# Squares on ScalarE, keys beside the first values, and a later state update in an eight-core decoder trunk

## The edit

It has three parts, made together.

1. ScalarE squares every `x` and `mem` unit (`square(n)`), each into its own quarter of `square_space`. VectorE adds them (`add_squares(n)`), 1024 columns at a time and then once 512. GpSimd does neither any more.
2. The stream brings `w_v`, `x`, `w_k` in turn. A `w_k` unit is now a quarter of the contraction for all four heads instead of one head, so each of its 128 partition rows is fetched in four pieces of 1 KB instead of one of 4 KB. `first_panels()` grows two value tiles and three key panels of block 0 together; value tiles 2 and 3 and key panel 3 follow.
3. In block b the state update of block b-1 moves back: `turn_keys(b-1, 0)` comes after three value tiles, and the last two `add_state` after `keys(b, 0)`. `update_state` moves behind `key_panel(b, 0)`, `weigh` behind `key_panel(b, 1)`, `newton(b+1)` behind `key_panel(b, 2)`, `sum_squares(b+1)` into `keys(b, 3)`. Values get 8 slots and gates two sets. ScalarE changes its table two times more in each block.

```diff
-    STREAM += [("w_v", kk), ("x", kk)]
-STREAM += [("w_k", j) for j in range(4)] + [("x", j) for j in range(4, 16)] + [("mem", 0), ("mem", 1)]
+    STREAM += [("w_v", kk), ("x", kk), ("w_k", kk)]
+STREAM += [("x", j) for j in range(4, 16)] + [("mem", 0), ("mem", 1)]
...
-        VN = BT + 1
+        VN = 2 * BT
+        v_slot = lambda n: (n - BT // 2) % VN
...
-        v_bank = lambda n: (2, 4, 0, 2)[n] if n < BT else VB + 2 * (n % 2)
+        v_bank = lambda n: VB + 2 * (n % 2)
+        k_bank = lambda n: M0 if n == 2 else KB + n % 2
...
+                source = t[name][:, :, at].rearrange("h p n -> p h n") if name == "w_k" else t[name][j]
+                sp.dma_start(parts(n)[0], source).then_inc(ld[n % RAW], 16)
...
-            for n, unit in enumerate(SQUARED):
...
-                    nc.gpsimd.tensor_tensor(summands, data, data, ALU.mult).then_inc(squared, 1)
...
-                    ins = nc.gpsimd.tensor_tensor(sq_sum[:, 0:size], other, part, ALU.add)
...
+            def first_panels():
+                for kk in range(4):
+                    for k in (2 * kk, 2 * kk + 1):
+                        pe.wait_ge(first_lo, 2) if k == 0 else ready(AT["x", kk])
+                        for i in range(2):
+                            ins = value_step(0, i, k)
...
+                    ready(AT["w_k", kk])
+                    if kk == 3:
+                        sum_squares(0)
+                    for k in (2 * kk, 2 * kk + 1):
+                        for h in range(3):
+                            ins = three(ps[:, k_bank(h)], panel_w(K_SLOT + h, k),
...
+            first_panels()
+            spread_rs(0)
+            values(0, 2)
+            values(0, 3)
+            keys(0, 3)
+            for b in range(1, BLOCKS):
+                values(b, 0)
+                if b == 1:
+                    sum_squares(1)
                 else:
+                    spread_rs(b)
+                    turn_columns(b - 1)
+                values(b, 1)
+                values(b, 2)
+                if b == 1:
+                    turn_gates(0)
+                turn_keys(b - 1, 0)
+                turn_keys(b - 1, 1)
+                values(b, 3)
+                if b == 1:
+                    spread_rs(1)
+                    turn_columns(0)
+                add_state(b - 1, 0, BT)
+                turn_keys(b - 1, 2)
+                add_state(b - 1, 1, BT)
+                turn_keys(b - 1, 3)
                 keys(b, 0)
+                add_state(b - 1, 2, BT)
+                add_state(b - 1, 3, BT)
+                keys(b, 1)
                 turn_gates(b)
                 keys(b, 2)
                 keys(b, 3)
...
+            def square(n):
+                group, j = divmod(SQUARED.index(STREAM[n]), 4)
+                if group and j == 0:
+                    act.wait_ge(ss_done, group)
+                nc.scalar.activation(square_space[:, j], raw[:, n % RAW, 0:UNIT], ACT.Square).then_inc(squared, 1)
...
+            def add_squares(n):
...
+                own.after(nc.vector.tensor_tensor(total, total, square_space[:, j], ALU.add))
```

More of the change, by code:

```diff
@@ L152, in slot @@
         def slot(s, low):
+            if s < V_SLOT:
+                return w_slots[:, s, low]
+            if s < X_SLOT:
+                return v_slots[:, s - V_SLOT, low]
             if s < SPARE_SLOT:
-                return split[:, s, low]
+                return x_slots[:, s - X_SLOT, low]
             return spare_slots[:, s - SPARE_SLOT, low] if s < LATE_SLOT else late_slots[:, s - LATE_SLOT, low]
-        turned = sb("turned", [P, 2, KT, OWN], FR)
+        with nc.sbuf_tensor("turned", [P, 2, KT, OWN], FR) as turned:
+            pass
+        square_space = sb("square_space", [P, 4, UNIT])
         u = sb("u", [P, HALO + BLK])
@@ L225, in program @@
         normed_out = row_bufs
[L226 to L227 removed]
+        x_probs = [squares, rows[:]]
         ps = es.enter_context(nc.psum_tensor("ps", [P, 8, BANK], F32))
@@ L281, in program, with parts @@
         WQ_BANK = M0, M1, 2, 3
-        v_bank = lambda n: (2, 4, 0, 2)[n] if n < BT else VB + 2 * (n % 2)
+        v_bank = lambda n: VB + 2 * (n % 2)
+        k_bank = lambda n: M0 if n == 2 else KB + n % 2
+        ss_bank = lambda n: (M1, KB, M0, M0, M0)[n]
+        def parts(n):
+            name, j = STREAM[n]
+            data = raw[:, n % RAW, 0:width(n)]
+            if name == "w_k":
+                at = slice(2 * j * P, 2 * (j + 1) * P)
+                return data.rearrange("p (h n) -> p h n", h=HEADS), [w_slots[:, :, low, at] for low in range(2)]
+            return data, [slot(slot_of(n), low)[:, 0:width(n)] for low in range(2)]
         RX_BANK = 0, M0
@@ L1005, in _, with soft_gates @@
             first_units()
-            advance(3)
-            nc.scalar.activation(first_squares[0], raw[:, 1, 0:UNIT], ACT.Square).then_inc(squared, 1)
-            advance(9)
+            square(1)
+            advance(12)
             guess(0)
-            advance(block_target(0, 0))
-            for b in range(BLOCKS):
-                for i in range(BT):
-                    keep_values(b, i)
-                    if b == 0 and i == BT - 1:
-                        spread_out(0)
-                    advance(block_target(b, i))
+            keep_values(0, 0)
+            spread_out(0)
+            keep_values(0, 1)
+            advance(13)
+            act.preload_act_table(ACT.Silu)
+            silu_panel(0)
+            advance(14)
+            keep_values(0, 2)
+            advance(15)
+            silu_panel(1)
+            advance(16)
+            keep_values(0, 3)
+            silu_panel(2)
+            act.preload_act_table_set(LOG_EXP)
+            guess(1)
+            def soft_gates(b):
                 act.wait_ge(mag_ready, b + 1)
@@ L1032, in _ @@
                 act.preload_act_table(ACT.Silu)
-                for h in range(HEADS):
+                for h in range(2, HEADS):
                     if b == LAST:
@@ L1219, in advance @@
                         continue
-                    hi, lo = (slot(slot_of(n), a) for a in range(2))
+                    data, (hi, lo) = parts(n)
                     if scaled(n):
@@ L1276, in log_gates @@
                 dve.wait_ge(v_out, BT * (b + 1))
-                own.after(nc.vector.tensor_tensor(gates[:], gates[:], bias[:].unsqueeze(1).to_broadcast([P, BT, 2 * HEADS]),
+                own.after(nc.vector.tensor_tensor(gates, gates, bias[:].unsqueeze(1).to_broadcast([P, BT, 2 * HEADS]),
                                                   ALU.add))
```

252 lines of the change are left out of this document (126 added, 126 removed).

## The program it belongs to

```python
h = rmsnorm(x, g_mix_pre)             # 2048 x 1024
proj = h @ w_in                       # pool | q | k | v | o | gates
k = silu(causal_depthwise_conv(proj[k columns], conv_qk))   # 4 taps
v = proj[v columns]; gates = proj[gate columns] + b_gate
# mLSTM: per head, over the sequence, stabilised
C_new = decay * C + sum_j wk_j * outer(k_j, v_j)
h_out = (A @ v + w_inter * q @ C) / max(|den|, exp(-m))
# then: pool mixer, output projection, x += rmsnorm(...)
# then: cross-attention into 256 memory rows, then SwiGLU (D_FF 2816)
```

## Where the time went without the edit

| | |
|---|---|
| median of 3 runs | 663.3 us (662.5 to 664.9) |
| span of the profiled execution, slowest core (core 6) | 661.2 us |
| spans of the other seven | 652.8 to 658.6 us |
| TensorE busy | 599.7 us (91%) |
| VectorE, ScalarE, GpSimd busy | 454.7, 270.7, 124.3 us |
| stage 1 (to the end of `keys(3, 3)`) | 0 to 261.07 us |

### Profiler output for the unedited kernel

The page is one execution under the profiler, slowest core; times in us unless marked ns, Lnnn a source line. Parts: engine busy times, 40 slices in busy tenths (PEclk is TensorE's granted clock), DMA queues, the critical chain, the costliest instruction groups (busy, mean ns, idle before and its releaser), DMA issues.

```text
span 661.2 us, 9888 instructions; the slowest of 8 cores (652.8 to 661.2 us)
## 1 busy us (share of the span) xinstructions
PE 599.7 (91%) x3916; PEld 545.1 (82%) x3916; DVE 454.7 (69%) x680; ACT 270.7 (41%) x476; POOL 124.3 (19%) x89
## 2 busy tenths in 40 slices
PE   4887979949998999799989999699899999999996
PEld 4775969749977988787978998587899999999995
DVE  3689962884385349989698879646776666666664
ACT  5451233203222313334746545534654444444443
POOL 2685721361031001421161104000000000000000
PEclk9996979969998999989999999989799999999998
DMA  6741201100100112313955763822366655655521
GB/s 169 223 154 32 64 12 54 63 0 34 64 33 33 64 33 64 112 65 126 274 173 147 230 198 101 231 95 72 107 222 209 207 190 187 188 176 194 184 94 63
DMA packets 23053, 81.72 MB, mean 124 GB/s; under 512 B 2720, under 2 KB 2720, under 8 KB 23008
## 3 DMA queue, kind: packets, MB, share of 16 engines
q1 hardware_dynamic: 21600, 76.59, 36.2%
q0 software_dynamic: 1264, 4.46, 2.3%
q10 hardware_dynamic: 144, 0.05, 0.0%
HBM read 80.04 MB, written 1.05 MB: 123 GB/s over the span
## 4 chain that ended last, share of the span: by engine, by line
PE 52%; DVE 32%; DMA 6%; ACT 5%; issue 3%; SPq 0%; DVEq 0%; ACTq 0%
PE ps L456 13%; PE ps L458 13%; PE ps L457 13%; DVE conv L1333 7%; PE ps L467 5%; PE ps L468 5%; DVE split L1229 5%; DVE late_slots L1224 2%; DVE conv L1331 2%; PE ps L535 2%; ACT split L942 1%; DMA raw<-in_w_v 1%; DVE split L1224 1%; DVE u L1344 1%; DMA raw<-in_wo 1%
## 5 line engine op out<-in xcount | busy, mean ns | idle before, releaser
L1229 DVE TENSOR_TENSOR split<-raw,split 128x1024 fp32r<-128x1024 f32 (+1 forms) x111 | 137.0, 1262 | 63.1 <-ACT split L942 63.0
L942 ACT ACTIVATE split<-raw 128x1024 fp32r<-128x1024 f32 (+1 forms) x117 | 119.0, 1049 | 16.3 <-DMA raw<-in_wo 8.8
L456 PE MATMUL ps<-turned,split 128*128 128x256 f32 x416 | 117.5, 282 | 0.8 <-DVE turned L1525 0.8
L458 PE MATMUL ps<-turned,split 128*128 128x256 f32 x416 | 117.6, 283 | 0.0
L457 PE MATMUL ps<-turned,split 128*128 128x256 f32 x416 | 117.5, 282 | 0.0
L456 PEld LDWEIGHTS ps<-turned,split 128*128 128x128 f32 x416 | 79.5, 191 | 1.9 <-issue 1.1
L457 PEld LDWEIGHTS ps<-turned,split 128*128 128x128 f32 x416 | 79.5, 191 | 0.9
L458 PEld LDWEIGHTS ps<-turned,split 128*128 128x128 f32 x416 | 80.1, 192 | 0.0
L1333 DVE SCALAR_TENSOR_TENSOR conv<-u,columns,conv 128x512 f32<-128x512 f32 (+1 forms) x60 | 54.9, 915 | 2.1
L467 PE MATMUL ps<-split,late_slots 128*128 128x264 f32 x192 | 49.5, 297 | 0.8 <-ACT gates L990 0.8
L456 PE MATMUL ps<-late_slots,split 128*128 128x512 f32 (+2 forms) x128 | 46.2, 361 | 3.3 <-DVE u L1378 3.0
(11 more groups left out here) (275 smaller groups left out, 1298.0 us busy)
## 6 DMA issues: line engine op xcount, KB each, us to landing
raw<-in_w_gate SPq DMA_DIRECT2D x22, 512.0 KB, 3.4
raw<-in_w_up SPq DMA_DIRECT2D x22, 512.0 KB, 4.4
raw<-in_w_down SPq DMA_DIRECT2D x22, 512.0 KB, 3.8
raw<-in_x SPq DMA_DIRECT2D x15, 512.0 KB, 3.8
raw<-in_wk SPq DMA_DIRECT2D x8, 512.0 KB, 3.5
raw<-in_w_out SPq DMA_DIRECT2D x8, 512.0 KB, 5.9
raw<-in_wq SPq DMA_DIRECT2D x8, 512.0 KB, 4.2
raw<-in_wv SPq DMA_DIRECT2D x8, 512.0 KB, 5.2
```

The costliest lines, as they stand in the source:

```text
L456: nc.tensor.matmul(out, w[0], x[0], start=start, stop=False)
L458: return nc.tensor.matmul(out, w[1], x[0], start=False, stop=stop)
L942: ins = nc.scalar.activation(hi[:, 0:width(n)], raw[:, n % RAW, 0:width(n)], ACT.Copy)
L1229: ins = nc.vector.tensor_tensor(lo[:, w], raw[:, n % RAW, w], hi[:, w].bitcast(F32), ALU.subtract)
```

## On the chip

Faster: a run takes 2.5% less time than it did.

| | before | after |
|---|---|---|
| median of the runs, us | 662.89 (658.69 to 664.88, 4 runs) | 646.27 (646.11 to 649.04, 4 runs) |
| span of the profiled core, us | 661.2 | 644.1 |
| median span of the eight cores, us | 656.1 | 640.2 |
| `keys(3, 3)` over, profiled core, us | 261.07 | 241.3 |
| the same, median of the eight cores, us | 259.0 | 237.8 |

The ratio is 0.9751, with a 95% interval of 0.9703 to 0.98: faster by 16.6 us, where 17.7 were forecast. The windows of the changed kernel stand first; the columns are those of the earlier trace rows.

The account below looks back on a forecast made before the run. TensorE was taken to pace both stages; stage 1's idle and lower-clock time falls from 39.8 to 21.6 us, 18.2 less; minus 0.5 gives 17.7, so the median goes from 663.3 to 645.6 us, range 638.5 to 653.

Parts of the forecast that it names:

- The first panels: Start of block 0: early gaps of 2.1 and 0.3 us, then TensorE sets the pace, ending at 40.9 us before clock loss.
- Wait of 4.6 us for ScalarE's copy: Block 1, value tile 2: TensorE waits 4.6 us for a PSUM pair ScalarE has not yet copied out.
- the added 1 us: First panels: 1 us allowed for the lower clock, since the early gaps fall where it still runs low.
- Wait of 6.6 us for weighed keys: Block 1, key panel 0: TensorE waits 6.6 us because VectorE splits and adds x before weighing keys 2 and 3.
- The lower clock behind them: Block 1, after its two long waits: TensorE at the lower clock loses 2.6 us per wait.
- Blocks 2 and 3: Later blocks of stage 1: some 54.8 us each, with only 0.9 us of turning and weighing bare in each.
- The load-bound rival: First panels: w_k loads 1.5 us longer, or cores slowing each other, end them 4 to 6 us later; about 651, chance 0.16.
- the slower one: First panels: 1 KB pieces paid by the piece, each w_k load 8.6 us more; 673 us, chance 0.04.
- the table loads: Rival, chain to block 1's value tile 2: unseen cost with two ScalarE table loads, 1.4 us for both; 647, chance 0.03.
- Stage 2 keeps its work and moves as a whole: Stage 2: claimed as long as before, so stage 1's gain passes to the total time.
- the split on GpSimd that the forecast took off at 0.5 us: End of stage 1: one split on GpSimd may fall on VectorE's last convolution, taking 0.5 us off the gain.
- the largest term: Stage 1's 8.5 and 3.4 us waits for the scale costed at zero, newton steps coming earlier, covered by one value tile.

Follow-up runs that it names:

- e8: The changed kernel with key weights stored in DRAM by quarter, 4 KB in one piece per partition instead of four of 1 KB; 653.55 us, ratio 0.9805.
- e2: The changed kernel with ScalarE's copy of block 1's first value tile moved ahead of block 0's last SiLU panel and its table loads; 648.23 us, ratio 0.9514.
- e3: The changed kernel with VectorE's weighing of block 0's key tiles 2 and 3 moved ahead of x splits and adds; 654.62 us, no ratio.
- e1: The kernel before with only the first part: ScalarE squares, VectorE adds, GpSimd does neither, old order kept; 648.91 us, ratio 0.9582.
- e6: The changed kernel with squares and adds put back on GpSimd (ScalarE squares the first four x panels), new order kept; 669.88 us, ratio 1.0107.
- e4: The changed kernel with both the early ScalarE copy (e2) and the early VectorE weighing (e3); 646.68 us, no ratio.
- e11: The kernel of e4 again, unchanged, timed beside the kernel before; 637.77 us, ratio 0.9557.
- e7: The kernel of e1 with VectorE's halves of block 1's last two x panels and their adds moved earlier; 643.37 us, ratio 0.968.
- e9: The kernel of e1 with GpSimd doing 12 multiplications and 32 additions on its own data that nobody waits for; 675.45 us, ratio 1.0171.

## Looking back

### Why the prediction was right, and where not

The time is within 0.7 us of the forecast, 646.27 against 645.6, and on the profiled core, the slowest, the chain can be followed link by link: span 644.1 against 643.5. Part of that is luck, as the last two points say.

- **The first panels** ended at 42.3 us on the profiled core, against 41.9, with gaps of 2.8 and 0.4 us (forecast 2.1 and 0.3). The other seven cores have no such gap beyond 0.3 us and ended at 39.0 to 40.4. The 1 KB pieces cost nothing (e8).
- **Wait of 4.6 us for ScalarE's copy**: 4.61 us, ended at 77.5, forecast 77.1 with the added 1 us. e2 shows that its cause was the one named: the convolution, the SiLU and the table load ahead of it.
- **Wait of 6.6 us for weighed keys**: 1.07 and 4.82 us, 5.9 in all, ended at 103.4, forecast 103.7 with the added 1 us. e3 shows the cause.
- **The lower clock behind them**: 2.1 us (tile 2 took 7.97 to the start of the next work, against 5.84) and 2.8 (8.42 against 5.62), forecast 2.6 each.
- **Blocks 2 and 3** 54.85 and 54.6 us, forecast 54.8, with one wait of 0.9 each.
- **The load-bound rival and the slower one** did not come about. The rival's premise did: `w_k` loads took 5.6 to 6.8 us by core against 4.0 to 4.9 before, about the 1.5 us more that it named, and on four cores over the 6 us given as a sign of being wrong, yet TensorE didn't wait for them for more than 0.4 us. Of the table loads, the copy starts 0.01 us behind the end of the load, as in the earlier trace rows.
- **"Stage 2 keeps its work and moves as a whole" was wrong.** From the end of the keys to the end of own panel 1 it was 7.9 us before and is 12.6 after: the wait of 2.2 us for the memory's scale, with own panel 1 at a clock of 0.59 (4.69 us; 3.1 before) and small groups at the same low clock. The cause is the split on GpSimd that the forecast took off at 0.5 us: it holds the convolution by 2.0 us, and the new order has put the newton steps for that scale behind this convolution. Stage 2 as a whole is 2.7 us longer, 402.8 against 400.1. Stage 1 gave 19.8 us where 18.2 were forecast, so the two misses nearly cancel, which is luck.
- **The step that failed is the reason given for the largest term.** I costed the two waits for the scale at zero because "the newton steps behind the 8.5 and the 3.4 us wait now come half a block ahead of their use", and wrote that without that cover of one value tile "they would be there again". e1 has no such cover and no such wait. They went with GpSimd's work, which had held VectorE for 8.4 and 3.3 us ahead of them. e6 shows the other side: with the new order and GpSimd at work, the whole gain is gone. Of the 29.5 us of idle time all but 10.8 go with GpSimd's work alone (e1). The prediction read the same rows as a stretching of long operations, and gave the convolution's 3.3 us only as what VectorE gets back. The order of the first panels and of the state update brought nothing that e1 does not have (237.8 against 236.4, 640.2 against 634.3), because its two new waits with their low clock, 4.6 + 4.8 + 2.1 + 2.8 = 14.3 us, ate what it saved. Without them (e4) it is worth 9.9 us over e1 at the end of the keys and 6.5 on the cores' spans (5.1 in e11). Against e7, the old order with one wait shortened, it is 3.5 us on the spans (2.1 in e11); over all executions e7 reads 631.4 to 634.9 us and e4's kernel 625.9 to 630.9, on other chips, so the new order is worth some 2 to 6 us once both are freed of such waits.

### What to carry to other kernels

Where a small operation of VectorE reads far over its usual time, look at what GpSimd does at that microsecond and whether both end together. If they do, first move GpSimd's work to an idle engine, alone, and measure, before reordering anything around the waits: the waits may all have one cause. After a reorder, look for the engine on which a copy or a weighing stands behind work that nobody is waiting for, as each such wait of 4 to 5 us cost another 1.4 to 2.8 in clock here.

### What the hardware did that I had not expected

- GpSimd and VectorE do not share, they exclude: an operation of 4 columns takes 0.16 us or until GpSimd's instruction is over (1.3, 1.8 and 2.2 us in e6). Work on GpSimd that no one waits for cost 31 us (e9).
- The same wait costs different cores different amounts of clock, and short ones are not free. In the changed kernel the three waits are equal on all eight cores to 0.02 us; the value tile behind the 4.6 us lost 1.4 to 2.6 us to the lower level, the key panel behind the 4.8 us 1.4 to 2.8, and own panel 1 behind the 2.17 us 1.4 to 1.6 on four cores and nothing on the other four.
- On three of eight cores of e1 TensorE stood 6.9 to 10.4 us in stage 2 for a chain that began with a load of `w_out`, and these cores ended at 640 to 643 us, the others at 631 to 636, though the work of that stage had not changed. What sets it was not tried.
